# A hybrid decoder layer on eight cores: the order of four output-projection blocks, and a tap that includes one more column

## The chip, the cores and the metric

The program runs on all 8 cores of one Trainium2 chip. Each core computes 64 of the 512 prompt tokens and one of the 8 decode tokens, and reads every weight itself; the cores exchange nothing. The metric is device time in microseconds (us) of the slowest core.

## The reference, cut to what matters

The layer mixes tokens (pooling and dilated attention), projects the result with one matrix, and then runs a feed-forward part with a short causal convolution along the tokens:

```python
mix = (jax.nn.sigmoid(z_pool) * y_pool + jax.nn.sigmoid(z_att) * y_att) @ w_out
x = x + gate_m * rms_norm(mix, g_post_mix)

h = modulate(rms_norm(x, g_pre_ffn), shift_f, scale_f)
hu_ext = jnp.concatenate([conv_hist, h @ w_up], axis=1)
hc = b_conv
for j in range(CONV_W):              # CONV_W = 3
    hc = hc + hu_ext[:, j:j + T] * w_conv[j]
a, b = jnp.split(hc, 2, axis=-1)
ffn = (jax.nn.gelu(a, approximate=True) * b) @ w_down
x = x + gate_f * rms_norm(ffn, g_post_ffn)
```

`D_MODEL` is 1024 and `D_FF` is 2816, so `w_out` is 1024x1024, `w_up` 1024x5632 and `w_down` 2816x1024, all in float32. For the 64 prompt tokens of a core the convolution reads two tokens ahead of them (the halo). For the decode token the two older taps come from a stored state, so only the newest tap reads this step's projection.

## The kernel before, in words

**Tiles.** The tokens of a core stand in 67 rows: 2 halo, 64 own, 1 decode (`M = 67`; `OWN = 64`, `MO = 65`, `HALO = 2`). Every weight comes as blocks of 1 MB, 128x2048 float32 (`raw`). A product is done in three passes: ScalarE rounds a block to `w_hi` (L601), VectorE computes the rest `w_lo = raw - w_hi` (L815), and TensorE adds hi by hi, hi by lo and lo by hi (L1099, L1100, L1101 in `rows_times`). A block of `w_out` or `w_up` covers four of the eight 128-row tiles of the contraction and 512 columns, so it is 4 x 3 = 12 matmuls of 67x512.

**The order of the work.** `steps()` writes out one list, `STEPS`, and every engine walks through that same list and does its own share of each step in order. `("own", what, n, half)` is one weight block: columns `512 n` to `512 n + 511`, first or second half of the contraction. The loads that SyncE issues follow the same list (`LOADS`, L159 to L180), and so do the splits: `ahead(i)` (L455) lets ScalarE and VectorE split up to two blocks beyond the step they are at (`AHEAD` names the exceptions: none beyond for `("own", "out", 1, 1)`). Split `n` uses one of three `w_hi`/`w_lo` slots and waits until TensorE has used block `n - 3` (`slot_free`, L447).

**The output projection.** Its input `zt` is transposed in two halves by the steps `("mT", 0)` and `("mT", 1)`: TensorE transposes four 128-column tiles (L1333), ScalarE rounds them into `mT_hi` (L744, L745) and VectorE computes `mT_lo` (L1005, L1007). A block with `half == 0` needs the first half of `mT` only, one with `half == 1` needs the second: `freed(pe, ("mT", half))` at L1245. After the blocks of one `n` are done, ScalarE squares and sums the 512 columns (L755), and after the first of these it loads the table for the square root (L759). The step `norm` follows: two rounds of mean, root and scaling on VectorE and ScalarE (L831 to L1021). Then TensorE transposes the result (L1341) and the feed-forward part starts. While the norm runs, TensorE works on the two last blocks of the modulation (L1159).

**The feed-forward part.** There are 11 column blocks (`UPC`), each with two halves of `w_up`. For block n, TensorE does the two halves, ScalarE copies the result out (L777), TensorE transposes it (step `huT`, L1348), and the convolution is done in transposed form, tokens along the free axis. ScalarE does the newest tap with the bias for the 64 own columns (L785, 4 instructions). VectorE (step `conv`) does the decode token's newest tap on its own (L1057), waits for itself (`mine()`), adds the stored part `hsc` to it (L1059), and adds the two older taps for the 64 own columns (L1061 and L1066, 4 instructions each). GpSimd has computed `hsc` once at the start of the program: the two products of the stored state, their sum, and the bias (L580 to L585). Gelu (L793, ScalarE) and the gate product (L589 to L593, GpSimd) follow, and the 11 `down` blocks come after all `up` blocks in the list.

VectorE's order in this part, for each pair of `up` halves, is: split, split, `conv` of an earlier block. ScalarE's is: tap, split, copy, gelu, split.

The lines that the change touches: the list of the output blocks at L112, `hsc` at L583 to L585, ScalarE's tap at L785, VectorE's decode tap at L1057 and L1058.

Of the kernel before, what the change touches and what calls it, by code (L numbers as in the profile page):

```python
# [7 lines left out]
ALU = mybir.AluOpType  # L8
ACT = mybir.ActivationFunctionType
# [8 lines left out]
OWN = SEQ // CORES  # L18
HALO = 2
# [10 lines left out]
FT = FF // P  # L30
# [7 lines left out]
M = HALO + OWN + 1  # L38
# [6 lines left out]
MO = OWN + 1  # L45
# [29 lines left out]
V_WC, V_BC = 72, 72 + 3 * 2 * FT  # L75
# [3 lines left out]
def steps():  # L79


    s = [("stats",), ("ada", 0), ("fold", 0), ("ada", 2), ("fold", 2), ("h", 0), ("ada", 1), ("V", 1, 0), ("fold", 1), ("ada", 3), ("fold", 3), ("h", 1)]

    late, folds = [("adl", n, h) for n in range(EARLY, LATE) for h in range(2)], []
    k0, k1, k2 = [[("K", g, h) for h in range(2)] for g in range(NG)]
    v0, v1, v2 = [[("V", g, h) for h in range(2)] for g in range(NG)]
    q = [[("own", "q", n, h) for h in range(2)] for n in range(NG)]
    s += [("rest",), q[0][0], v1[1], q[0][1]]
    far = [q[1][0], ("qT", 0), q[1][1], v0[0], k0[0], ("qT", 1), k0[1], ("kN", 0), v0[1], *k1, *q[2], ("qT", 2), *k2, ("kN", 1), v2[0], ("kN", 2), v2[1]]
    far = [x for st in far for x in ((st, ("vf", st[1])) if st[0] == "V" and st[1] and st[2] else (st,))]  # L90
    s.insert(s.index(v1[1]) + 1, ("vf", 1))
    for st in far:
        s += [st, *folds]
        folds = []
        n = LATE_AFTER.get(st, 0)
        for x in late[:n]:
            s.append(x)
            if x[2]:
                folds.append(("fold", x[1]))
        late = late[n:]  # L100
    assert not late and not folds
    fill = [("own", "u", n, h) for n in range(2) for h in range(2)] + [("own", "z", n, h) for n in range(4) for h in range(2)]
    for p in range(PAIRS):
        a, b = 2 * p, 2 * p + 1
        s += [("scores", p), fill.pop(0), ("exp", a)]
        if p:
            s.append(("PV", a - 1))
        s += [fill.pop(0), ("exp", b), ("T", a), fill.pop(0) if p < PAIRS - 1 else ("pool",), ("T", b), ("PV", a)]
    s += [("map",), ("PV", NS - 1), fill.pop(0), ("oT",)]
    assert not fill  # L110
    s += [("own", "pp", 0, 0), ("own", "pp", 0, 1), ("own", "pa", 0, 0), ("own", "pp", 1, 0), ("own", "pp", 1, 1), ("mT", 0), ("own", "pa", 1, 0)]
    s += [("own", "out", 0, 0), ("mT", 1), ("own", "out", 0, 1), ("own", "out", 1, 0), ("own", "out", 1, 1)]  # L112

    s += [("norm",)] + [("ada", n) for n in range(LATE, NADA)] + [("hT2",)]
    after_first = {0: ("fold", LATE), 1: ("fold", LATE + 1)}

    main = [("own", "up", i, h) for i in range(UPC) for h in range(2)] + [("down", i) for i in range(UPC)]
    for i, st in enumerate(main):
        s.append(st)
        if i in after_first:  # L120
            s.append(after_first[i])
        for lag, kind in ((6, "gate"), (5, "gelu"), (3, "conv"), (2, "huT")):
            n, odd = divmod(i - lag, 2)
            if not odd and 0 <= n < UPC:
                s.append((kind, n))
    return s + [("end",)]
# [59 lines left out]
for s, (_, st) in enumerate(SUBS):  # L186
# [7 lines left out]
    b = min(allowed, key=lambda x: last_in.get(x, -1) if x < 6 or x in last_in else s - len(allowed))  # L194
# [93 lines left out]
def program(nc, ins, outs):  # L288
    with ExitStack() as ctx:
# [55 lines left out]
        vec, band = new("vec", [NVEC]), new("band", [4, M])  # L345
# [5 lines left out]
        conv_hist, hsc, hsc_t = new("conv_hist", [2, 2 * FT]), new("hsc", [2 * FT]), new("hsc_t", [2 * FT])  # L351
# [45 lines left out]
        hu, cv, gm = late("hu", [UPC, 512]), late("cv", [3, 4, MO]), late("gm", [3, 2, MO])  # L397
# [19 lines left out]
        tap2, gelud, gated, g_lod, hsc_ready = (sem(x) for x in ("tap2", "gelud", "gated", "g_lod", "hsc_ready"))  # L417
# [154 lines left out]
        @block.gpsimd  # L572
        def _(pool):
            mark, mine = stepper(pool, pool_step)
            pool.memset(ones[:, :], 1.0).then_inc(ones_set, 1)

            pool.wait_ge(misc_in, 32)
            pool.wait_ge(vec_in, 16)
            w = vec[:, V_WC:V_WC + 6 * FT].rearrange("p (j t) -> p j t", j=3)
            mark(pool.tensor_tensor(hsc_t[:, :], conv_hist[:, 0, :], w[:, 0, :], ALU.mult))  # L580
            mark(pool.tensor_tensor(hsc[:, :], conv_hist[:, 1, :], w[:, 1, :], ALU.mult))
            mine()
            mark(pool.tensor_tensor(hsc[:, :], hsc[:, :], hsc_t[:, :], ALU.add))  # L583
            mine()
            pool.tensor_tensor(hsc[:, :], hsc[:, :], vec[:, V_BC:V_BC + 2 * FT], ALU.add).then_inc(hsc_ready, 1)  # L585
            for n in range(UPC):
                pool.wait_ge(gelud, n + 1)
                g, c, at = gm[:, n % 3, :, :], cv[:, n % 3, 2:4, :], slice(2 * n, 2 * n + 2)
                mark(pool.tensor_tensor(gT_hi[:, at, :], g, c, ALU.mult))  # L589
                pool.tensor_tensor(g, g, c, ALU.mult).then_inc(gated, 1)  # L590
                mine()
                pool.wait_ge(gated, n + 1)
                pool.tensor_tensor(gT_lo[:, at, :], g, gT_hi[:, at, :].bitcast(F32), ALU.subtract).then_inc(g_lod, 1)  # L593

        @block.scalar
        def _(act):
# [15 lines left out]
            for i, st in enumerate(STEPS):  # L612
# [13 lines left out]
                if kind == "ada" or kind == "adl":  # L626
                    n = st[1]
                    if kind == "ada" or st[2]:
                        b = full(act, ("ada", n))
# [7 lines left out]
                if kind == "h":  # L637
# [4 lines left out]
                    for q in range(8 * p, 8 * p + 8):  # L642
                        c, k = PIECES[q]
# [8 lines left out]
                if kind == "K":  # L652
                    for t in range(2):
                        b = full(act, (*st, t, 0))
# [3 lines left out]
                if kind == "kN":  # L658
                    g = st[1]
                    b = full(act, st)  # L660
# [7 lines left out]
                if kind == "V" and st[2] == 1:  # L668
                    g = st[1]
                    if g:  # L670
                        b = full(act, ("V", g, 4))
# [3 lines left out]
                        for j in (0, 1):  # L675
                            b = full(act, ("V", g, j))
# [101 lines left out]
                if kind == "huT":  # L778
                    n = st[1]
                    b = tiles4(full(act, st))  # L780
                    if n >= 3:
                        act.wait_ge(gated, n - 2)
                    for j in range(4):
                        t = 4 * n + j
                        ins_ = act.activation(cv[:, n % 3, j, 0:OWN], b[:, j, HALO:HALO + OWN], ACT.Identity,  # L785
                                              bias=vec[:, V_BC + t:V_BC + t + 1], scale=vec[:, V_WC + 4 * FT + t:V_WC + 4 * FT + t + 1])
                        ins_.then_inc(tap2, 1)
                if kind == "gelu":
# [18 lines left out]
        def _(dve):  # L807
# [34 lines left out]
            for i, st in enumerate(STEPS):  # L842
# [204 lines left out]
                if kind == "conv":  # L1047
# [6 lines left out]
                    dve.wait_ge(tap2, 4 * n + 4)  # L1054
                    c = cv[:, n % 3, :, :]
                    t0 = V_WC + 4 * n
                    mark(dve.tensor_tensor(c[:, :, OWN:MO], b[:, :, M - 1:M], vec[:, t0 + 4 * FT:t0 + 4 * FT + 4].unsqueeze(2), ALU.mult))  # L1057
                    mine()  # L1058
                    mark(dve.tensor_tensor(c[:, :, OWN:MO], c[:, :, OWN:MO], hsc[:, 4 * n:4 * n + 4].unsqueeze(2), ALU.add))  # L1059
                    for j in range(4):  # L1060
                        mark(dve.scalar_tensor_tensor(c[:, j, 0:OWN], b[:, j, 1:1 + OWN], vec[:, t0 + 2 * FT + j:t0 + 2 * FT + j + 1], c[:, j, 0:OWN], ALU.mult, ALU.add))  # L1061
# [425 lines left out]
```

## Time and profile before

| what | us |
|---|---|
| median of the 2 runs shown (450.32 and 465.53) | 457.93 |
| the profiled execution's own time | 451.69 |
| its span on the slowest core (core 3) | 449.4 |
| spans of its other cores | 441.6 to 448.9 |
| TensorE busy on core 3 | 394.5 (88%) |
| VectorE busy | 268.5 (60%) |
| ScalarE busy | 233.8 (52%) |

The span runs from the first to the last instruction of a core; the profiled execution's own time is 2.3 us longer. A rise or fall of the span of the slowest core is read as the same rise or fall of the time. The busy shares are means over stages with different limits, so a stage is read by its own windows.

### The profile page before, as it was taken

Reading aid. Unit: us, or ns where it says so; the run is one execution under the profiler, and the core shown is the slowest. Engines: PE = TensorE matmul, PEld = TensorE weight load, DVE = VectorE, ACT = ScalarE, POOL = GpSimd, SP = SyncE. Lnnn points to the kernel's source line nnn. Section 1 sums busy time; section 2 is a strip of 40 time slices with the busy share of each in tenths; the row PEclk is TensorE's granted clock in tenths of the full one; section 3 lists DMA queues with packets and bytes.
Section 4 is the critical chain, followed back from the end, with each engine's and each line's share of the span. In section 5 each row is a group of like instructions: output and inputs, shape, how many; then the busy total and the mean of one; then the engine's idle time right before and its main releaser. Section 6 shows DMA issues by size and latency. Waiting matters only on the chain.

```text
span 449.4 us, 6136 instructions; the slowest of 8 cores (441.6 to 449.4 us)
## 1 busy us (share of the span) xinstructions
PE 394.5 (88%) x2360; PEld 264.8 (59%) x2360; DVE 268.5 (60%) x437; ACT 233.8 (52%) x288; POOL 36.0 (8%) x42
## 2 busy tenths in 40 slices
PE   0868989899998999999989989997939889899993
PEld 0634656586984788765755658763425555555551
DVE  1178463525215222224686875598469899999983
ACT  2435644534124212243828445664466898898751
POOL 0000000000000000000000000000000234433800
PEclk9956999999998999999999999998879999999997
DMA  7999499999999999994999999599999999999501
GB/s 193 323 341 312 155 243 253 310 275 273 296 285 270 308 303 282 251 293 169 284 253 279 278 262 343 192 312 315 341 319 340 357 327 306 316 333 328 192 2 24
DMA packets 17970, 121.73 MB, mean 271 GB/s; under 512 B 3035, under 2 KB 3419, under 8 KB 4723
## 3 DMA queue, kind: packets, MB, share of 16 engines
q1 hardware_dynamic: 17154, 119.75, 87.2%
q10 hardware_dynamic: 788, 1.60, 1.1%
q8 instruction: 19, 0.31, 0.3%
q14 instruction: 9, 0.07, 0.1%
HBM read 120.13 MB, written 12.28 MB: 295 GB/s over the span
## 4 chain that ended last, share of the span: by engine, by line
PE 51%; DVE 14%; DMA 13%; issue 9%; ACT 9%; SPq 2%; POOL 1%; ACTq 0%; DVEq 0%; POOLq 0%
PE bank L1196 10%; PE bank L1099 10%; PE bank L1101 9%; PE bank L1100 9%; DVE w_lo L815 6%; DMA raw<-in_w_v 5%; DMA raw<-in_w_ada 5%; ACT w_hi L601 4%; DMA raw<-in_w_q 3%; PE bank L1170 2%; PE bank L1269 2%; PE bank L1184 2%; PE bank L1295 1%; DVE cv L1061 1%; DVE S L948 1%
## 5 line engine op out<-in xcount | busy, mean ns | idle before, releaser
L815 DVE TENSOR_TENSOR w_lo<-raw,w_hi 128x2048 fp32r<-128x2048 f32 x73 | 166.8, 2296 | 101.6 <-ACT w_hi L601 101.3
L601 ACT ACTIVATE w_hi<-raw 128x2048 fp32r<-128x2048 f32 x73 | 139.6, 1915 | 67.6 <-DMA raw<-in_w_k 20.7
L1099 PE MATMUL bank<-w_hi,h_hi 128*67 128x512 f32 (+1 forms) x168 | 69.4, 413 | 11.3 <-DVE w_lo L815 8.4
L1101 PE MATMUL bank<-w_hi,h_lo 128*67 128x512 f32 (+1 forms) x168 | 66.9, 398 | 0.0
L1100 PE MATMUL bank<-w_lo,h_hi 128*67 128x512 f32 (+1 forms) x168 | 66.8, 398 | 0.0
L589 POOL TENSOR_TENSOR gT_hi<-gm,cv 128x130 fp32r<-128x130 f32 x11 | 21.5, 1951 | 341.3 <-ACT gm L793 341.3
L1099 PEld LDWEIGHTS bank<-w_hi,h_hi 128*67 128x67 f32 (+1 forms) x168 | 27.2, 162 | 31.5 <-issue 21.9
L1196 PE MATMUL bank<-h_hi,w_hi 128*128 128x258 f32 (+1 forms) x160 | 35.1, 284 | 0.0
L1196 PE MATMUL bank<-h_hi,w_lo 128*128 128x258 f32 (+1 forms) x160 | 34.8, 282 | 0.0
L1196 PE MATMUL bank<-h_lo,w_hi 128*128 128x258 f32 (+1 forms) x160 | 34.8, 282 | 0.0
L1101 PEld LDWEIGHTS bank<-w_hi,h_lo 128*67 128x67 f32 (+1 forms) x168 | 27.1, 161 | 12.5 <-issue 0.6
L1100 PEld LDWEIGHTS bank<-w_lo,h_hi 128*67 128x67 f32 (+1 forms) x168 | 27.2, 162 | 11.0 <-issue 1.2
L1099 PE MATMUL bank<-w_hi,own_hi 128*67 128x512 f32 (+1 forms) x72 | 29.5, 409 | 2.2 <-DVE kT L924 1.8
L1101 PE MATMUL bank<-w_hi,own_lo 128*67 128x512 f32 (+1 forms) x72 | 29.0, 402 | 0.0
L1100 PE MATMUL bank<-w_lo,own_hi 128*67 128x512 f32 (+1 forms) x72 | 28.8, 400 | 0.0
L1196 PEld LDWEIGHTS bank<-h_hi,w_hi 128*128 128x128 f32 x160 | 25.7, 189 | 1.9 <-issue 1.7
L1196 PEld LDWEIGHTS bank<-h_hi,w_lo 128*128 128x128 f32 x160 | 25.8, 189 | 0.0
L1196 PEld LDWEIGHTS bank<-h_lo,w_hi 128*128 128x128 f32 x160 | 25.7, 189 | 0.0
L636 ACT ACTIVATE ada_rows<-bank 128x512 f32<-128x512 f32 x12 | 7.0, 594 | 30.4 <-PE bank L1159 15.9
L948 DVE CUSTOM_DVE_ANT_0 S<-bank,mask 67x512 f32<-67x512 f32 (+2 forms) x32 | 16.9, 569 | 6.5 <-PE bank L1269 6.1
L1159 PE MATMUL bank<-raw,siluT 128*32 128x512 f32 x96 | 15.4, 752 | 5.6 <-DMA raw<-in_w_ada 5.6
L785 ACT ACTIVATE cv<-bank,vec 128x64 f32<-128x64 f32 x44 | 14.2, 404 | 11.5 <-PE bank L1348 11.5
(191 smaller groups left out, 531.9 us busy)
## 6 DMA issues: line engine op xcount, KB each, us to landing
raw<-in_w_ada SPq DMA_DIRECT2D x24, 1024.0 KB, 17.5
raw<-in_w_up SPq DMA_DIRECT2D x22, 1024.0 KB, 9.2
raw<-in_w_down SPq DMA_DIRECT2D x11, 1024.0 KB, 7.3
raw<-in_w_z SPq DMA_DIRECT2D x8, 1024.0 KB, 21.4
out_cache<-in_cache SPq DMA_DIRECT2D x18, 414.0 KB, 16.1
raw<-in_w_v SPq DMA_DIRECT2D x6, 1024.0 KB, 13.7
raw<-in_w_q SPq DMA_DIRECT2D x6, 1024.0 KB, 17.3
raw<-in_w_k SPq DMA_DIRECT2D x6, 1024.0 KB, 21.7
```

Of the source, the lines that this page charges most:

```text
L589: mark(pool.tensor_tensor(gT_hi[:, at, :], g, c, ALU.mult))
L601: act.activation(w_hi[n % SLOTS][:, :], raw[BUF[s]][:, :], ACT.Copy).then_inc(hi_act, 1)
L785: ins_ = act.activation(cv[:, n % 3, j, 0:OWN], b[:, j, HALO:HALO + OWN], ACT.Identity, bias=vec[:, V_BC + t:V_BC + t + 1], scale=vec[:, V ...
L815: dve.tensor_tensor(w_lo[n % SLOTS][:, :], raw[BUF[s]][:, :], w_hi[n % SLOTS][:, :].bitcast(F32), ALU.subtract).then_inc(lo_dve, 1)
L948: dve.tensor_tensor_reduce(S[0:M, e, lo:hi], b[0:M, 0:hi - lo], mask[0:M, lo:hi], -1.0, BIG, ALU.add, ALU.min, smax[0:M, e, c:c + 1]).then ...
L1099: pe.matmul(out, hi[:, kt, cols], a, start=first and j == 0, stop=False)
L1100: pe.matmul(out, hi[:, kt, cols], b, start=False, stop=False)
L1101: ins_ = pe.matmul(out, lo[:, kt, cols], a, start=False, stop=last and j == len(kts) - 1)
L1159: ins_ = pe.matmul(b[32 * (k % 4):32 * (k % 4) + 32, :], siluT[:, k, :], raw[BUF[s]][:, 512 * (k % 4):512 * (k % 4) + 512], start=k < 4, s ...
L1170: ins_ = pe.matmul(b[32 * k:32 * k + 32, :], siluT[:, 4 * h + k, :], raw[BUF[s]][:, 512 * k:512 * k + 512], start=h == 0, stop=h == 1)
L1184: ins_ = pe.matmul(b[:, 2 * j:2 * j + 2], ada_rows[:, ADA_SLOT[n], j * P:(j + 1) * P], fold[:, 0:2], start=True, stop=True)
L1196: last.append(pe.matmul(o[:, 0:cs.stop - cs.start], w, x[:, k, cs], start=k == 0 and j == 0, stop=k == KT - 1 and j == 2))
```

## The change

The two middle blocks of the output projection change places in the list: both blocks over the first four tiles come before the two over the last four. ScalarE's tap takes 65 columns in place of 64, so it includes the decode token's column with its bias. VectorE's instruction for that column and the wait behind it are gone, and GpSimd no longer adds the bias to `hsc`. The norm is left alone.

```diff
@@ -109,7 +109,7 @@
     s += [("own", "pp", 0, 0), ("own", "pp", 0, 1), ("own", "pa", 0, 0), ("own", "pp", 1, 0), ("own", "pp", 1, 1), ("mT", 0), ("own", "pa", 1, 0)]
-    s += [("own", "out", 0, 0), ("mT", 1), ("own", "out", 0, 1), ("own", "out", 1, 0), ("own", "out", 1, 1)]
+    s += [("own", "out", 0, 0), ("mT", 1), ("own", "out", 1, 0), ("own", "out", 0, 1), ("own", "out", 1, 1)]
@@ -580,9 +580,7 @@
             mine()
-            mark(pool.tensor_tensor(hsc[:, :], hsc[:, :], hsc_t[:, :], ALU.add))
-            mine()
-            pool.tensor_tensor(hsc[:, :], hsc[:, :], vec[:, V_BC:V_BC + 2 * FT], ALU.add).then_inc(hsc_ready, 1)
+            pool.tensor_tensor(hsc[:, :], hsc[:, :], hsc_t[:, :], ALU.add).then_inc(hsc_ready, 1)
@@ -782,7 +780,7 @@
-                        ins_ = act.activation(cv[:, n % 3, j, 0:OWN], b[:, j, HALO:HALO + OWN], ACT.Identity,
+                        ins_ = act.activation(cv[:, n % 3, j, 0:MO], b[:, j, HALO:HALO + MO], ACT.Identity,
@@ -1054,8 +1052,6 @@
                     t0 = V_WC + 4 * n
-                    mark(dve.tensor_tensor(c[:, :, OWN:MO], b[:, :, M - 1:M], vec[:, t0 + 4 * FT:t0 + 4 * FT + 4].unsqueeze(2), ALU.mult))
-                    mine()
                     mark(dve.tensor_tensor(c[:, :, OWN:MO], c[:, :, OWN:MO], hsc[:, 4 * n:4 * n + 4].unsqueeze(2), ALU.add))
```

## Rows read from the trace of the kernel before

**Rows 1.** The page, span in 40 slices: granted TensorE clock in tenths.
```profile
PEclk9956999999998999999999999998879999999997
```

**Rows 2.** Windows, core 3: PE, PEld, DVE, ACT, POOL busy, clock, DMA.
```profile
308.91:311.57 2.66, 0.44 (x5) 0.30 (x5) 2.57 (x3) 1.05 (x3) 0.00 (x0) 0.80 1.00 330
311.57:317.32 5.75, 5.75 (x14) 3.19 (x15) 2.29 (x1) 1.65 (x2) 0.00 (x0) 0.50 0.98 301
...
351.90:419.60 67.70, 61.30 (x288) 35.45 (x287) 66.41 (x131) 56.48 (x81) 28.23 (x30) 1.00 0.98 325
419.60:440.24 20.64, 19.70 (x86) 11.39 (x85) 16.39 (x8) 11.93 (x9) 6.32 (x3) 1.00 0.12 48
```

**Rows 3.** Timeline, output projection, core 3: start, us, engine, work, [idle before <-releaser].
```profile
305.28 0.42 PE L1099 MATMUL bank<-w_hi,mT_hi 128*67 128x512 f32 x1 [0.33 <-issue]
...
307.84 0.40 PE L1101 MATMUL bank<-w_hi,mT_lo 128*67 128x512 f32 x1
...
308.69 2.28 DVE L815 TENSOR_TENSOR w_lo<-raw,w_hi 128x2048 fp32r<-128x2048 f32 x1
...
308.91 0.44 PE L1333 MATMUL bank<-ident,zt 67*128 67x67 f32 x4 [0.68 <-DVE zt L999]
...
309.77 1.10 ACTq L749 DMA_DIRECT2D brows_f<-in_g_rows  x1
310.89 0.42 DVE L1005 SCALAR_TENSOR_TENSOR mT_lo<-bank,mT_hi 128x260 fp32r<-128x260 f32 x1
...
311.57 0.69 PE L1099 MATMUL bank<-w_hi,mT_hi 128*67 128x512 f32 x1 [2.21 <-DVE mT_lo L1007]
...
312.92 2.29 DVE L815 TENSOR_TENSOR w_lo<-raw,w_hi 128x2048 fp32r<-128x2048 f32 x1 [1.41 <-ACT w_hi L601]
...
317.69 1.28 ACT L759 ACT_TABLE_LOAD   x1
...
322.76 0.59 ACT L755 ACTIVATE xn_rows<-bank 67x512 f32<-67x512 f32 x1 [1.76 <-PE bank L1101]
```

**Rows 4.** Timeline, feed-forward part, core 3, two pairs of `up` halves.
```profile
367.12 4.48 DVE L815 TENSOR_TENSOR w_lo<-raw,w_hi 128x2048 fp32r<-128x2048 f32 x2
...
369.55 0.42 PE L1099 MATMUL bank<-w_hi,h_hi 128*67 128x512 f32 x1 [0.70 <-DVE w_lo L815]
...
371.52 0.16 DVE L1057 TENSOR_TENSOR cv<-bank,vec 128x4 f32<-128x4 f32 x1
371.71 0.19 DVE L1059 TENSOR_TENSOR cv<-cv,hsc 128x4 f32<-128x4 f32 x1
...
373.61 4.62 DVE L815 TENSOR_TENSOR w_lo<-raw,w_hi 128x2048 fp32r<-128x2048 f32 x2
...
373.97 1.92 ACT L601 ACTIVATE w_hi<-raw 128x2048 fp32r<-128x2048 f32 x1
...
382.65 0.42 PE L1099 MATMUL bank<-w_hi,h_hi 128*67 128x512 f32 x1 [0.62 <-DVE w_lo L815]
```

**Rows 5.** DMA, the load of the third output block, issued at 284.26: us to landing.
```profile
raw<-in_w_out SPq DMA_DIRECT2D x1, 1024.0 KB, 13.4
```

**Rows 6.** Windows, first `up` matmul to last convolution tap: core 0, core 3.
```profile
331.96:418.21 86.25, 79.82 (x355) 45.83 (x356) 80.87 (x141) 69.83 (x93) 28.24 (x30) 0.97 0.99 324
...
334.58:419.68 85.10, 78.70 (x355) 45.36 (x356) 80.61 (x141) 69.83 (x93) 28.23 (x30) 0.98 0.98 328
```

**Rows 7.** The tile `cv`, core 3: ns min/median/max, first and last start.
```profile
L785 ACT ACTIVATE cv<-bank,vec x44: 396/404/413, 346.6 to 413.1; 128x64 f32<-128x64 f32 x44
...
L1057 DVE TENSOR_TENSOR cv<-bank,vec x11: 155/156/159, 351.9 to 417.5; 128x4 f32<-128x4 f32 x11
```

**Rows 8.** Waits from 334 to 430, the one of ScalarE's splits: us, times, longest.
```profile
ACT w_hi L601 <- PE bank L1101: 4.1, 4, 1.2
```

**Rows 9.** DMA, the first `w_up` load, issued at 297.92: us to landing.
```profile
raw<-in_w_up SPq DMA_DIRECT2D x1, 1024.0 KB, 13.6
```

**Rows 10.** Chain that ended last, its longest load: start, us, what.
```profile
56.55 24.42 DMA raw<-in_w_v
```

## The prediction, made before the changed kernel ran

> **What bounds the kernel now.** I read the page first. Its row of the granted clock shows where TensorE works below full speed: at the start, and in three slices near three quarters of the span [rows 1]. That is the end of the output projection and the start of the feed-forward part. The windows show it in size: from 308.91 to 311.57 TensorE is busy 0.44 of 2.66 us, and in the 5.75 us after it the granted clock is 0.50, which is 1.2 of 2.4 GHz [rows 2]. In the long stretch of the feed-forward part (351.90 to 419.60) the clock is 1.00, VectorE is busy 66.41 of 67.70 us and TensorE 61.30, so VectorE limits there; in the last 20.64 us TensorE is busy 19.70 and limits [rows 2].
>
> The timeline then says what each stage waits for. In the output projection, TensorE finishes its first block at 308.24 (307.84 + 0.40), idles 0.68 until it can transpose the second half, and then 2.21 until `mT_lo` is there. `mT_lo` is late because VectorE runs a split from 308.69 first [rows 3]. From 311.57 the matmuls are slow, and the squares of the last block start at 322.76; everything up to the feed-forward part hangs on them. In the feed-forward part each pair of `up` halves has TensorE wait for a split on VectorE (0.70 and 0.62 us in two of them) [rows 4].
>
> **The order of the blocks.** The second block, (1,0), now needs only the first half of `mT`, so it starts when the transposes are out: 308.91 + 0.44 = 309.35. Its own split takes the second place, which was done before 308.69, where VectorE starts the next. In the first block 11 matmul starts take 307.84 - 305.28 = 2.56 us, 0.233 each, 2.79 for 12 [rows 3]. At that pace (1,0) runs to 312.14. The third, (0,1), needs `mT_lo`, which is done at about 311.5 (310.89 + 0.42 and its small second part), and the split of 308.69, so it doesn't wait: to 314.93. The fourth is what is late next: its split ends at 312.92 + 2.29 = 315.21, as before, because ScalarE gets to its half only behind the issue of a transfer that holds its queue for 1.10 us from 309.77 [rows 3]. In the feed-forward part a matmul starts 0.15 after the split it waits for (two 2.28 splits from 367.12 give 369.40, the matmul 369.55) [rows 4]. So the fourth block runs from 315.36, its last matmul ends 2.56 + 0.40 later at 318.32, and the squares start at 318.36 in place of 322.76: **4.4 us** less.
>
> About half of that is the wait, the rest the clock: 36 matmuls at 0.233 are 8.4 us, and took 11.1 before. I take the clock to stay at 1.00, because the idles that remain (0.68, and 0.43 before the fourth block) are of the size of those in the feed-forward part, where TensorE idles 67.70 - 61.30 = 6.4 us in some ten pairs at a clock of 1.00 [rows 2, 4]. If it falls all the same, as before from 310.5 on and for 6.8 us (the 5.75 and, for a mean of 0.80 over 2.66 us, 1.06 ahead of it [rows 2]), 21 or 22 matmuls are done by 317.3 (5 at full pace, 16 at 0.43) and the other 14 need 3.3: the end is near 320.7 and the gain 2.1. Above, the stage can't save more than 4.8: that is all of it without the last wait. Both ends are kept.
>
> What moves along: ScalarE now splits the first `up` block before it squares the first half of the columns. That split costs 1.9 from 312.9 and ends at 314.8 [rows 3, 4], before the columns are done at 315.1; squares (0.8 with the read of their sum), table load (1.28) and its seed then end near 317.4, still ahead of 318.36 [rows 3]. On SyncE's queue the small load of `x_rows` comes ahead of the third block's weights and not behind it: its weights, issued at 284.26, landed 13.4 later at 297.7 [rows 5] and go out some 2 us later now. VectorE takes its share of that split at 308.69, so ScalarE must have begun by 306.8 [rows 3, 4]: 9 us of cover. I cost both at nothing; without its cover the first would hold the norm back by what it is late, and the second the third block. The modulation's two blocks on TensorE move with the end; behind them stand 4 us of idle.
>
> The norm is unchanged and so comes 4.4 us earlier as a whole. Behind it the clock is low once more, and that stretch needn't keep its length: on core 0 first `up` matmul to last tap took 86.25 us, on core 3 85.10, at granted means of 0.97 and 0.98 [rows 6]. So an unlucky position costs up to 1.15, a lucky one nothing; I take the middle, **0.5 lost**.
>
> **The decode column.** Removed are 11 VectorE instructions of 0.156 us with a wait for themselves; the next starts 371.71 - 371.52 = 0.19 later, so 11 x 0.19 = 2.1 us of VectorE's time [rows 4, 7]. All of it would be on the path if VectorE alone set the pace. Two loops compete. VectorE alone: two splits without a wait, 371.52 - 367.12 = 4.40, and a convolution, 373.61 - 371.52 = 2.09, are 6.49 per pair. The other goes through ScalarE: split, `up` block, transpose, tap, ScalarE's half of a split (373.97 to 375.89), VectorE's second split, convolution, first split. It is closed after two pairs, 382.65 - 369.55 = 13.10, or 6.55 per pair [rows 4]. That the second split waits for ScalarE shows in the pair of splits from 373.61, 4.62 long where an undisturbed one has 4.48: the second starts at 373.61 + 4.62 - 2.28 = 375.95, just behind ScalarE's 375.89. The mean pair is (417.5 - 351.9) / 10 = 6.56 [rows 7]: the second loop binds. It holds one convolution in two pairs, so it falls to 12.91, 6.455 per pair; VectorE alone would be at 6.30. Ten pairs at 0.105 and a part of the last convolution make **1.1 us** less. The ends are 2.1 above and 0 below; below nothing I see no mechanism but the tap's width. For that, 404 ns for 64 columns give at most 6.3 ns for a further one, 44 x 6.3 = 0.28 us in all, if none of the 404 ns were fixed [rows 7]. A split of 2048 columns in 1.92 us, 0.94 ns a column [rows 4], puts it at 0.04, and I take 0.
>
> The rest, from 419.60, is TensorE's, released by the split that follows the last convolution, so what is saved by then stays saved [rows 2]. GpSimd's bias addition came once, before any of this; nothing waited for it: 0.
>
> **The sum.** 451.69 (the profiled execution) - 4.4 - 1.1 + 0.5 = **446.7 us**, 1.1% less. The runs shown lie at 450.32 and 465.53 with a median of 457.93, so the profile stands near the lower; I forecast against it.
>
> **The rivals.** *The clock falls all the same.* For it: the gaps don't vanish, one of 0.68 remains. Against: the feed-forward part keeps its clock with idles like it. Gain 2.1 in place of 4.4: 449.0. The Trainium skill, "TensorE: Matmul & The Clock Gate", section "A second HAM failure mode: psum-queue depth-cycling", tells of a kernel whose short idles between groups of matmuls made the clock go up and down; by that this rival would win, while the 1.00 of the long stretch [rows 2] is against it.
>
> *VectorE's time counts in full.* For it: 98% busy in the stretch. Against: the 4.62 of every second pair of splits. All 2.1: 445.7. The Trainium skill, "Perfetto Trace Analysis", section "Identifying the Most-Contended Engine", takes occupancy as the measure for the vector engine and says to improve the fullest engine first; by that rule alone this rival holds.
>
> *The convolution gives nothing*, because ScalarE's part of the loop takes back in waits what VectorE saves. For it: the second loop binds already. Against: one convolution in two pairs lies in that loop too. 451.69 - 4.4 + 0.5 = 447.8.
>
> *The loads take it back.* Feed-forward weights of 2 MB per pair already move at 325 GB/s [rows 2]; if the earlier start uses up their lead, the pace is that of the transfers and the end is where it was: 451.7. Against: ScalarE's splits wait 4.1 us in that part, all for TensorE and none for a load [rows 8].
>
> *Slower: ScalarE stuck behind a load.* The split of the first `up` block is now ahead of both squares in ScalarE's order. Its load is issued at 297.92 and landed 13.6 later, at 311.5 [rows 9]. Behind it come 1.9 of split, 0.8 of squares and 1.5 of table, 4.3 with small gaps, so it delays the norm from a landing at 314.1 on, and makes the kernel slower from 319.1, 21.2 us after the issue (322.76 + 1.1 - 0.5 - 4.3). The longest load on the chain took 24.42 [rows 10]: that would land at 322.3, the last squares start at 326.6, 3.8 after those of before, and the time is 451.69 + 3.8 - 1.1 + 0.5 = 454.9.
>
> **How the numbers follow.** Forecast 0.55; clock falls 0.15; full VectorE gain 0.12; no convolution gain 0.09; loads 0.05; stuck ScalarE 0.04. The forecast's own range is 444.8 to 448.2 (4.8 and 2.1 saved and no second loss; no convolution gain and 0.9 lost). The range for all is 442.5 to 453: down by what executions differ (450.32 against 451.69) and a clock that does better than I think, up past the loads. About 2% can be told from no change by a measurement here; 2% less is 442.7 and needs everything at its best end and more, 0.07; 2% more is 460.7, beyond every case, 0.03 for what I don't see; within, 0.90.
>
> **What would show it.** Right: the second block starts within half a microsecond of the transposes, no 2.21 idle, a granted clock of 1.00 from there to the last block, a wait of 0.2 to 0.5 before the fourth block, the squares 13.1 after the first output matmul (17.5 before); the mean pair at 6.45 to 6.46 with splits that still wait for ScalarE in part. Wrong: a window at 0.50 among the four blocks, a pair at 6.37 or at 6.56, ScalarE idle for a load before the squares, or splits of `up` blocks that wait for loads.

## The result, and the profile after

The changed kernel took 447.52 us in the median of 11 runs, the kernel before 451.61 in the median of 10 beside it. The ratio is 0.9922, with a 95% interval of 0.9905 to 0.9939: some 3.5 us less, within 2% but clear of no change. The medians are over all runs, while every ratio in this document leaves out the runs (three of the 11 and four of the 10 here) in which one die was slower at a lower granted clock. The profiled execution took 447.18 us, with a span of 444.9 on its slowest core, core 7; the forecast was 446.7. The forecast's own difference, 5.0 from 451.69, would have been a ratio of 0.989, just outside the interval.

The change moves the line numbers: what was L1099 to L1101 is now L1095 to L1097, the split L815 is L813, the addition of `hsc`, L1059 before, is L1055, and the first of the two older taps, L1061 before, is L1057.

The stages of the slowest cores (core 3 before, core 7 after), each from one start in the timeline to the next, show where the time went:

| stage | before | after | difference | the prediction's term |
|---|---|---|---|---|
| program start to first output matmul | 305.28 | 304.75 | -0.53 | 0 |
| to the squares of the last block | 17.48 | 12.72 | -4.76 | -4.4 |
| to the norm's transposes | 7.88 | 7.87 | -0.01 | 0 |
| to the first convolution | 21.26 | 22.32 | +1.06 | +0.5 |
| eleven convolutions with the pairs between them | 67.70 | 67.53 | -0.17 | -1.1 |
| to the end of the span | 29.80 | 29.71 | -0.09 | 0 |
| sum | 449.40 | 444.90 | -4.50 | -5.0 |

The first row lies ahead of the output blocks: their first matmul starts between 298.6 and 305.3 on the cores before and between 298.4 and 304.8 after, so its -0.53 is no more than what the cores of one execution differ by.

The page's row of the granted clock, after, 40 slices; it answers to [rows 1]:

```profile
PEclk9955999999999999999999999999959999999997
```

The dip of three slices has become one slice. The windows of core 7 after tell which (stretch, length, busy time and instructions of PE, PEld, DVE, ACT and POOL, granted clock, DMA share, GB/s): the four output blocks, the low stretch, the norm's transposes to the first convolution, and the convolutions.

```profile
304.75:317.48 12.73, 11.94 (x56) 6.69 (x60) 10.58 (x8) 8.02 (x10) 0.00 (x0) 1.00 1.00 322
324.28:334.52 10.24, 6.12 (x20) 3.77 (x21) 7.77 (x23) 6.57 (x8) 0.00 (x0) 0.50 0.99 324
...
325.34:347.66 22.32, 19.26 (x77) 11.14 (x78) 17.45 (x26) 15.18 (x17) 0.00 (x0) 0.79 0.99 328
...
347.66:413.10 65.44, 59.20 (x279) 34.20 (x278) 64.58 (x111) 55.32 (x80) 26.92 (x28) 1.00 1.00 341
```

The windows of core 3 before, its transposes to the first convolution:

```profile
330.64:351.88 21.24, 18.37 (x76) 10.66 (x77) 17.33 (x26) 15.15 (x17) 0.00 (x0) 0.84 0.99 331
```

The output blocks run at a clock of 1.00, where 5.75 us of them ran at 0.50 before [rows 2]. The low stretch behind the norm is still there, and it is longer: 10.24 us.

The timeline of the output projection, core 7 after (start, us, engine, work, idle before and its releaser):

```profile
304.75 0.42 PE L1095 MATMUL bank<-w_hi,mT_hi 128*67 128x512 f32 x1 [0.35 <-issue]
...
308.38 0.44 PE L1329 MATMUL bank<-ident,zt 67*128 67x67 f32 x4 [0.67 <-DVE zt L997]
...
308.63 0.42 PE L1095 MATMUL bank<-w_hi,mT_hi 128*67 128x512 f32 x1
...
309.24 0.73 ACTq L747 DMA_DIRECT2D brows_f<-in_g_rows  x1
...
310.36 0.42 DVE L1003 SCALAR_TENSOR_TENSOR mT_lo<-bank,mT_hi 128x260 fp32r<-128x260 f32 x1
...
312.02 4.49 DVE L813 TENSOR_TENSOR w_lo<-raw,w_hi 128x2048 fp32r<-128x2048 f32 x2 [1.04 <-ACT w_hi L599]
...
314.46 0.42 PE L1095 MATMUL bank<-w_hi,mT_hi 128*67 128x512 f32 x1
...
317.47 0.59 ACT L753 ACTIVATE xn_rows<-bank 67x512 f32<-67x512 f32 x1 [0.89 <-PE bank L1097]
```

Read it beside [rows 3]. The matmul at 308.63 is the first of block (1,0): it has no idle time before it, where 2.21 us stood. `mT_lo` comes as late as before (310.36, 1.98 behind the transposes), but now the 12 matmuls of (1,0) lie ahead of the block that needs it. The fourth block starts at 314.46, when the first of the two splits from 312.02 is done; the third ended at 314.35, so 0.11 us of waiting is left there.

The tile `cv` on core 7 after (ns minimum, median, maximum; first and last start), which answers to [rows 7]:

```profile
L783 ACT ACTIVATE cv<-bank,vec x44: 396/407/417, 342.3 to 408.6; 128x65 f32<-128x65 f32 x44
...
L1055 DVE TENSOR_TENSOR cv<-cv,hsc x11: 157/381/432, 347.7 to 413.1; 128x4 f32<-128x4 f32 x11
...
L587 POOL TENSOR_TENSOR gT_hi<-gm,cv x11: 1577/1903/2344, 351.9 to 416.2; 128x130 fp32r<-128x130 f32 x11
```

ScalarE's tap takes 407 ns for 65 columns, 404 for 64 [rows 7]. L1057 of before is gone, but the addition that followed it, 0.19 us in [rows 4], has a median of 0.381. Before, on core 3, it was half that:

```profile
L1059 DVE TENSOR_TENSOR cv<-cv,hsc x11: 167/189/243, 352.1 to 417.7; 128x4 f32<-128x4 f32 x11
```

The mean pair is (413.1 - 347.7) / 10 = 6.54 us, against 6.56. The pieces around one convolution of core 7 after show where VectorE's time stayed:

```profile
365.53 1.91 POOL L587 TENSOR_TENSOR gT_hi<-gm,cv 128x130 fp32r<-128x130 f32 x1 [3.54 <-ACT gm L791]
367.08 0.38 DVE L1055 TENSOR_TENSOR cv<-cv,hsc 128x4 f32<-128x4 f32 x1
367.38 0.85 DVE L1057 SCALAR_TENSOR_TENSOR cv<-bank,vec,cv 128x64 f32<-128x64 f32 x4
367.40 0.41 POOL L588 TENSOR_TENSOR gm<-gm,cv 128x130 f32<-128x130 f32 x1
...
347.66 0.16 DVE L1055 TENSOR_TENSOR cv<-cv,hsc 128x4 f32<-128x4 f32 x1
```

GpSimd's first gate product (L587) ends at 367.44, and the addition ends at 367.46. The first convolution, at 347.66, comes before GpSimd has any product, and there the same addition takes 0.16. Core 3 before, GpSimd at the convolution of [rows 4]:

```profile
369.96 1.91 POOL L589 TENSOR_TENSOR gT_hi<-gm,cv 128x130 fp32r<-128x130 f32 x1 [3.55 <-ACT gm L793]
371.84 0.41 POOL L590 TENSOR_TENSOR gm<-gm,cv 128x130 f32<-128x130 f32 x1
```

There the product ends at 371.87, and the addition at 371.71 + 0.19 = 371.90. In both traces the addition ends 0.02 to 0.03 us behind the product in all ten convolutions that have one. From the first instruction behind the split to the first older tap both kernels take 0.30 us (371.52 to 371.82 before, 367.08 to 367.38 after). The removed instruction lay beside this wait.

### The profile page after: what moved, and what is told of

It reads as the page before. It is cut to its first block, busy times and chain, and to the rows that moved or that the text cites. A ratio compares the mean times of both kernels' runs of the same rounds, so it can differ in the third digit from the quotient of the medians.

```text
span 444.9 us, 6124 instructions; the slowest of 8 cores (438.1 to 444.9 us)
## 1 busy us (share of the span) xinstructions
PE 394.4 (89%) x2360; PEld 265.6 (60%) x2360; DVE 268.7 (60%) x426; ACT 233.5 (52%) x288; POOL 35.6 (8%) x41
## 4 chain that ended last, share of the span: by engine, by line
PE 55%; DVE 15%; ACT 9%; DMA 9%; issue 8%; SPq 1%; POOL 1%; ACTq 0%; DVEq 0%; POOLq 0%
PE bank L1095 11%; PE bank L1096 11%; PE bank L1097 11%; PE bank L1192 10%; DVE w_lo L813 7%; DMA raw<-in_w_ada 5%; ACT w_hi L599 5%; DMA raw<-in_w_q 2%; PE bank L1166 2%; PE bank L1291 2%; PE bank L1265 2%; PE bank L1180 2%; DMA raw<-in_w_v 2%; DVE cv L1057 1%; DVE S L946 1%
## 5 line engine op out<-in xcount | busy, mean ns | idle before, releaser
L813 DVE TENSOR_TENSOR w_lo<-raw,w_hi 128x2048 fp32r<-128x2048 f32 x73 | 166.7, 2296 | 96.2 <-ACT w_hi L599 95.9
L1095 PE MATMUL bank<-w_hi,h_hi 128*67 128x512 f32 (+1 forms) x168 | 70.9, 422 | 10.7 <-DVE w_lo L813 7.7
L1097 PE MATMUL bank<-w_hi,h_lo 128*67 128x512 f32 (+1 forms) x168 | 68.2, 406 | 0.0
L1096 PE MATMUL bank<-w_lo,h_hi 128*67 128x512 f32 (+1 forms) x168 | 68.2, 406 | 0.0
L587 POOL TENSOR_TENSOR gT_hi<-gm,cv 128x130 fp32r<-128x130 f32 x11 | 21.3, 1936 | 336.8 <-ACT gm L791 336.8
L1095 PEld LDWEIGHTS bank<-w_hi,h_hi 128*67 128x67 f32 (+1 forms) x168 | 28.0, 166 | 30.9 <-issue 21.1
L1097 PEld LDWEIGHTS bank<-w_hi,h_lo 128*67 128x67 f32 (+1 forms) x168 | 27.9, 166 | 12.9 <-issue 0.8
L1096 PEld LDWEIGHTS bank<-w_lo,h_hi 128*67 128x67 f32 (+1 forms) x168 | 28.1, 167 | 11.3 <-issue 1.4
L1095 PE MATMUL bank<-w_hi,own_hi 128*67 128x512 f32 (+1 forms) x72 | 29.0, 403 | 0.8 <-DVE kT L922 0.6
L1097 PE MATMUL bank<-w_hi,own_lo 128*67 128x512 f32 (+1 forms) x72 | 28.3, 393 | 0.0
L783 ACT ACTIVATE cv<-bank,vec 128x65 f32<-128x65 f32 x44 | 14.3, 406 | 11.4 <-PE bank L1344 11.4
```

Source lines behind the costliest of these rows:

```text
L783: ins_ = act.activation(cv[:, n % 3, j, 0:MO], b[:, j, HALO:HALO + MO], ACT.Identity, bias=vec[:, V_BC + t:V_BC + t + 1], scale=vec[:, V_W ...
L813: dve.tensor_tensor(w_lo[n % SLOTS][:, :], raw[BUF[s]][:, :], w_hi[n % SLOTS][:, :].bitcast(F32), ALU.subtract).then_inc(lo_dve, 1)
L1095: pe.matmul(out, hi[:, kt, cols], a, start=first and j == 0, stop=False)
L1096: pe.matmul(out, hi[:, kt, cols], b, start=False, stop=False)
L1097: ins_ = pe.matmul(out, lo[:, kt, cols], a, start=False, stop=last and j == len(kts) - 1)
```

## The experiments

**The theories.** *For the missing gain of the convolution*: the addition reads two SBUF tiles, `cv` and `hsc`, and GpSimd's product also reads SBUF. VectorE's split, which reads two SBUF tiles as well, keeps the product out until it ends; then the product, queued first, runs for its last part, and the addition waits for it. The removed L1057 reads PSUM, so it could run meanwhile: it cost nothing. Rivals: whichever instruction comes first behind a split takes longer; or ScalarE's part of the loop takes the gain back, as the prediction had it. *For the order*: the wait and the clock each carry about half. Rivals: one of them carries all, or the decode column has a share in it.

**The two parts of the change alone.** `e1_order_only` is the kernel before with the new list:

```diff
-    s += [("own", "out", 0, 0), ("mT", 1), ("own", "out", 0, 1), ("own", "out", 1, 0), ("own", "out", 1, 1)]
+    s += [("own", "out", 0, 0), ("mT", 1), ("own", "out", 1, 0), ("own", "out", 0, 1), ("own", "out", 1, 1)]
```

> The new order of the output blocks alone, with the convolution of before. New theory (port): the removed instruction lay wholly under a wait for GpSimd's product, so the order carries the whole gain: ratio to before 0.992 to 0.993, the windows from the first output matmul to the last squares 12.5 to 13.2 us (17.5 before), a mean pair of 6.56 us. Theory of the prediction (the convolution gives 1.1 us): the ratio is about 0.0024 higher than that of the whole change, 0.9945 to 0.995.

Measured: 446.09 against 449.76, ratio 0.9916 (0.9893 to 0.9939). The windows of its slowest core, core 4 (output blocks; first to last convolution):

```profile
303.11:315.66 12.55, 11.88 (x56) 6.69 (x60) 10.68 (x8) 8.02 (x9) 0.00 (x0) 1.00 1.01 315
346.20:411.83 65.63, 59.20 (x279) 34.24 (x278) 64.43 (x122) 55.31 (x80) 27.11 (x28) 1.00 1.00 340
```

The order alone gives the whole gain: 12.55 us for the output blocks at a clock of 1.00, and an unchanged pair of 6.56.

`e2_conv_only` is the changed kernel with the old list:

```diff
-    s += [("own", "out", 0, 0), ("mT", 1), ("own", "out", 1, 0), ("own", "out", 0, 1), ("own", "out", 1, 1)]
+    s += [("own", "out", 0, 0), ("mT", 1), ("own", "out", 0, 1), ("own", "out", 1, 0), ("own", "out", 1, 1)]
```

> The convolution's change alone, with the order of before. New theory (port): VectorE's add, now the first instruction of the convolution, takes 0.38 us in place of 0.19 in 10 of 11 convolutions and ends within 0.03 us of the end of GpSimd's first product each time; mean pair 6.54, ratio 0.999 to 1.000. Theory of the prediction: mean pair 6.455, ratio 0.9976. Third theory (the first VectorE instruction behind a split is always late by 0.2 us): the same add of 0.38, but also in the first convolution, where GpSimd does nothing yet.

Measured: 449.85 against 449.76, ratio 1.000 (0.9985 to 1.0015). The decode column is worth nothing that can be measured in the time. Its additions, core 6:

```profile
L1055 DVE TENSOR_TENSOR cv<-cv,hsc x11: 157/378/432, 351.1 to 416.5; 128x4 f32<-128x4 f32 x11
```

The 157 is again the first convolution, which also comes first behind a split, but with GpSimd idle. That speaks against the rival that the place behind a split costs the time.

**Taking the addition out of GpSimd's way.** `e3_add_late` is the changed kernel with the addition behind the first four older taps, which read PSUM and one SBUF tile:

```diff
-                    mark(dve.tensor_tensor(c[:, :, OWN:MO], c[:, :, OWN:MO], hsc[:, 4 * n:4 * n + 4].unsqueeze(2), ALU.add))
...
+                    mark(dve.tensor_tensor(c[:, :, OWN:MO], c[:, :, OWN:MO], hsc[:, 4 * n:4 * n + 4].unsqueeze(2), ALU.add))
                     mine()
```

> The whole change, and VectorE's add of the stored part moved behind the first four tap instructions, which read one tensor of SBUF each and one of PSUM. New theory (port): the add is then past the end of GpSimd's product and takes 0.16 to 0.19 us; the first taps start at once behind the split; a convolution takes about 1.95 us in place of 2.17, and by the loop through ScalarE the mean pair falls from 6.54 to 6.44 to 6.46: 0.9 to 1.1 us less than the whole change, ratio to before 0.9895 to 0.990. Third theory: the first tap takes over the 0.2 us, nothing changes against the whole change, 0.992.

Measured: 445.37 against 449.76, ratio 0.9895 (0.9866 to 0.9924). The timeline of VectorE and GpSimd on core 0:

```profile
359.70 2.29 DVE L813 TENSOR_TENSOR w_lo<-raw,w_hi 128x2048 fp32r<-128x2048 f32 x1 [0.25 <-ACT w_hi L599]
361.91 0.85 DVE L1056 SCALAR_TENSOR_TENSOR cv<-bank,vec,cv 128x64 f32<-128x64 f32 x4
362.68 0.15 DVE L1057 TENSOR_TENSOR cv<-cv,hsc 128x4 f32<-128x4 f32 x1
...
363.77 4.49 DVE L813 TENSOR_TENSOR w_lo<-raw,w_hi 128x2048 fp32r<-128x2048 f32 x2
...
360.41 1.91 POOL L587 TENSOR_TENSOR gT_hi<-gm,cv 128x130 fp32r<-128x130 f32 x1 [3.77 <-ACT gm L791]
```

The addition takes 0.15, the taps start when the split ends, and a convolution is 363.77 - 361.91 = 1.86 long, where it was 2.09 in both kernels. From the first to the last convolution it is 64.4 us on all cores, 1.0 less than after: 6.44 per pair. The 0.23 that each convolution loses come back as 0.10 per pair, and VectorE now waits 0.25 for ScalarE ahead of the second split of every second pair: the loop through ScalarE sets the pace, as the prediction had it. The ratios of this kernel and of the changed one overlap in their intervals, so this microsecond is shown by the traces and not by the times alone.

`e4_no_product` leaves the addition in its place and takes GpSimd's reads away; it leaves out the gate product (GpSimd writes zeros), so the feed-forward part adds nothing:

```diff
-                mark(pool.tensor_tensor(gT_hi[:, at, :], g, c, ALU.mult))
-                pool.tensor_tensor(g, g, c, ALU.mult).then_inc(gated, 1)
+                mark(pool.memset(gT_hi[:, at, :].bitcast(F32), 0.0))
+                pool.memset(gT_lo[:, at, 0:1].bitcast(F32), 0.0).then_inc(gated, 1)
...
-                pool.tensor_tensor(gT_lo[:, at, :], g, gT_hi[:, at, :].bitcast(F32), ALU.subtract).then_inc(g_lod, 1)
+                pool.memset(gT_lo[:, at, :].bitcast(F32), 0.0).then_inc(g_lod, 1)
```

> The whole change, with GpSimd's gate products left out: it writes zeros in their place and reads nothing, so the down projection multiplies zeros. New theory (port): the add takes 0.16 us in all 11 convolutions, where it stands, and the mean pair falls to 6.44 to 6.46, as where the add is moved. Third theory: the add stays at 0.38 us and the mean pair at 6.54. Zeros may also ease TensorE's load in the last part, so the pairs are read and not the time alone.

Measured: 445.18 against 449.76, ratio 0.9893 (0.9873 to 0.9913). Its additions, core 5:

```profile
L1055 DVE TENSOR_TENSOR cv<-cv,hsc x11: 159/159/162, 346.6 to 411.0; 128x4 f32<-128x4 f32 x11
```

All eleven are short though each stands first behind a split, and the first to the last convolution takes 64.42. The zero that stands in the product's place runs beside the split:

```profile
357.25 2.29 DVE L813 TENSOR_TENSOR w_lo<-raw,w_hi 128x2048 fp32r<-128x2048 f32 x1 [0.25 <-ACT w_hi L599]
357.93 0.21 POOL L587 MEMSET gT_hi<- 128x130 f32 x1 [6.52 <-ACT gm L791]
```

So it is GpSimd's product that makes the addition long, and neither its place nor ScalarE. That it is the product's reading, and not another side of that instruction, fits the 0.21 of an instruction that only writes, but the edit took both away. The zeros don't ease the last part: from the start of the last tap to the end of the span it takes 29.96 us, and 29.87 in `e3_add_late` (core 0).

**Wait or clock.** `e5_warm_wait` is the kernel before, with nine matmuls that nobody reads put into its wait between the output blocks:

```diff
+                    if j:
+                        freed(pe, ("mT", 0))
+                        for _ in range(9):
+                            pe.matmul(bank[6][0:M, 0:6 * MU], own_hi[:, 0, 0:M], own_hi[:, 0:6, :], start=True, stop=True)
```

> The kernel before, with 9 matmuls of 492 columns into a free PSUM bank behind the second transposes, where TensorE waits 2.2 us for the second half of mT; their result is read by nobody. It takes the clock's part of the old stage away and leaves the wait. Theory: the granted clock stays at 1.00, the 36 matmuls behind the wait take 8.4 us in place of 11.1, the stage falls from 17.5 to 14.8 us on the cores with the long slow stretch, and the wait itself (about 2.2 us) is the rest of what the new order saved; ratio 0.994 to 0.996 if the second slow stretch stays as it is. Rival (the clock falls for another reason than the idle time, as the total load of the die): the clock still goes to 0.50 and the stage stays at 17.5.

Measured: 447.88 against 450.17, ratio 0.9958 (0.994 to 0.9975). The windows of core 1 (output blocks; transposes and wait; the later low stretch):

```profile
302.88:317.77 14.89, 14.02 (x65) 7.91 (x69) 9.93 (x8) 8.02 (x10) 0.00 (x0) 1.00 1.00 319
306.51:309.16 2.65, 2.42 (x13) 1.37 (x14) 2.56 (x3) 0.58 (x3) 0.00 (x0) 1.00 1.00 322
324.25:334.49 10.24, 5.79 (x19) 3.56 (x20) 7.73 (x24) 6.89 (x8) 0.00 (x0) 0.50 1.00 335
```

With the wait in place but filled, the clock stays at 1.00 and the stage takes 14.89 in place of 17.48: 2.6 us are the clock's. From there to the 12.55 of `e1_order_only` are 2.3 us, the wait's. The two of the prediction, 2.7 and about half, are shown apart. In the time 1.9 us show. The later low stretch is 10.24 long here and on four other cores; whether that gives back a part of the 2.6 isn't shown.

**The second low stretch.** `e6_warm_norm` is `e3_add_late` with 14 matmuls that nobody reads ahead of the norm's transposes and 11 behind them:

```diff
+                    freed(pe, ("mT", 1))
+                    for _ in range(14):
+                        pe.matmul(bank[7][0:M, 0:6 * MU], own_hi[:, 0, 0:M], own_hi[:, 0:6, :], start=True, stop=True)
...
+                    for _ in range(11):
+                        pe.matmul(bank[7][0:M, 0:6 * MU], own_hi[:, 0, 0:M], own_hi[:, 0:6, :], start=True, stop=True)
```

> The version with the add moved, and 14 such matmuls ahead of and 11 behind the transposes between norm and feed-forward part, where TensorE idles 4.3 and 2.9 us. Theory (the second slow stretch costs time): the clock stays at 1.00 there, from the norm's transposes to the first up matmul 3.9 us (4.19 before), from there to the first convolution 16.5 to 17.0 (18.2 to 19.1 with the add moved); 1.2 to 2.0 us less than without them, ratio to before 0.985 to 0.987. Rival (VectorE's splits set the pace of that start anyway): under 0.3 us.

Measured: ratio 0.9884 (0.9856 to 0.9913) against 0.9895 for `e3_add_late`: by the times alone no difference. In the trace the low stretch is gone on all cores, and from the transposes to the addition of the first convolution all of them take 21.22 to 21.25 us, where `e3_add_late` took 22.2 to 23.3. So the gain of 0.9 to 2.1 us is shown by the traces and not by the times, where the intervals overlap. The wait before the fourth output block is still there on some cores (1.36 us on core 7, none on core 5). Core 5, the slowest, transposes to addition:

```profile
326.38:347.62 21.24, 20.08 (x94) 11.50 (x95) 18.15 (x30) 15.40 (x18) 0.00 (x0) 1.00 0.99 340
```

**The wait before the fourth block.** It differs from core to core. Core 4 of the changed kernel:

```profile
304.42 1.72 ACTq L747 DMA_DIRECT2D brows_f<-in_g_rows  x1
306.24 3.72 ACT L599 ACTIVATE w_hi<-raw 128x2048 fp32r<-128x2048 f32 x2 [1.74 <-issue]
...
310.63 0.42 PE L1095 MATMUL bank<-w_hi,mT_hi 128*67 128x512 f32 x1 [1.06 <-DVE w_lo L813]
```

The issue of the second gate-row transfer holds ScalarE for 1.72 us here and 0.73 on core 7. `e7_rows_later` is `e3_add_late` with both transfers issued in the norm, behind ScalarE's first root:

```diff
-                    if j:
-                        act.dma_start(brows[0:PADROWS, :, :], gate_rows(2)).then_inc(brow_in, 16)
-                        act.dma_start(brows_f[0:PADROWS, :, :], gate_rows(3)).then_inc(browf_in, 16)
...
+                    act.dma_start(brows[0:PADROWS, :, :], gate_rows(2)).then_inc(brow_in, 16)
+                    act.dma_start(brows_f[0:PADROWS, :, :], gate_rows(3)).then_inc(browf_in, 16)
```

> The version with the add moved, and ScalarE's two transfers of the gate rows issued in the norm, behind its root, and not behind the second transposes, where they hold up the split of the fourth output block. Theory: the split starts about 0.9 us earlier, the wait ahead of the fourth block (0.0 to 0.9 us, by core) is gone and the stage is 12.4 to 12.5 us on every core; 0 to 0.7 us less on the slowest core. Rival: ScalarE waits there for a weight slot or a load and the wait stays.

Measured: 444.39 against 450.17, ratio 0.9878 (0.985 to 0.9906). All cores take 12.42 to 12.46 us for the output blocks, and none waits before the fourth. By the times alone it isn't told apart from `e3_add_late`. On core 3 of it the issues stand where ScalarE waits anyway:

```profile
315.63 0.20 ACT L607 ACTIVATE nrm<-nrm 67x1 f32<-67x1 f32 x1 [0.47 <-DVE nrm L829]
315.64 0.34 ACTq L756 DMA_DIRECT2D brows<-in_g_rows  x1
316.01 0.76 ACTq L757 DMA_DIRECT2D brows_f<-in_g_rows  x1
318.13 0.63 ACT L762 ACTIVATE xn_rows<-x_rows 67x512 f32<-67x512 f32 x1 [2.30 <-DVE x_rows L1012]
```

**All together.** `e8_all` has the edits of `e3_add_late`, `e6_warm_norm` and `e7_rows_later`, each as shown above.

> The two edits together, on the version with the add moved. If both theories hold, 1.4 to 2.5 us less than with the add moved alone: ratio to before 0.984 to 0.987.

Measured: 442.53 against 450.17, ratio 0.9846 (0.983 to 0.9863): faster than the kernel before, and than the changed one, whose interval against that kernel is 0.9905 to 0.9939. The windows of core 3, its slowest (output blocks; transposes to the first addition; first to last addition):

```profile
303.88:316.30 12.42, 11.74 (x56) 6.75 (x60) 10.68 (x8) 8.04 (x10) 0.00 (x0) 1.00 0.99 334
324.18:345.41 21.23, 20.07 (x94) 11.52 (x95) 18.13 (x31) 15.44 (x19) 0.00 (x0) 1.00 1.00 342
345.41:409.80 64.39, 59.33 (x277) 34.18 (x276) 62.51 (x112) 54.97 (x80) 27.57 (x29) 1.00 0.99 343
```

## Why the prediction came out as it did

**The order of the blocks: right in mechanism, 0.4 too small.** The second block starts with the transposes, the 2.21 is gone, the clock stays at 1.00 and the squares start at 12.72, predicted 13.1. The step that was mis-sized is the fourth block's start. It was carried over "as before" behind an issue of 1.10 us; that issue took 0.73 on core 7, and the fourth block began 0.37 earlier, counted from the first (314.46 - 304.75 = 9.71, predicted 315.36 - 305.28 = 10.08). The forecast wait of 0.43 was 0.11 on core 7, 0.56 to 1.06 on cores 2, 4 and 6, and none on cores 0, 1 and 3: the prediction took from one core one value of a duration that spreads from 0.52 to 1.72 over the cores after.

**The rival that the clock falls all the same: refuted.** All eight cores stay at 1.00 in the four blocks, with a wait of 0.67 and, on core 4, one of 1.06 among them. `e5_warm_wait` shows that the low clock cost 2.6 us there. The Trainium skill, "TensorE: Matmul & The Clock Gate", section "A second HAM failure mode: psum-queue depth-cycling", tells of a clock that goes up and down with short idles between groups of matmuls; by that this rival would have won, and these rows are against it.

**The second low stretch: right in sign, larger.** 0.5 was taken as the middle of 0 to 1.15. On the slowest cores the loss is 1.06, and in the median over all cores 0.8. The stretch is 10.24 us long on six of eight cores after, and on one of eight before, where the others have 6.8. In these 16 traces all seven long stretches begin ahead of the norm's transposes and all nine short ones behind them (before, core 3: 330.98, with the transposes at 330.64; after, core 7: 324.28 and 325.34). But the new order isn't what makes it long: `e2_conv_only` and `e5_warm_wait`, which keep the old order, have the long one on five of eight cores each, and a median over the cores of 22.3 to 22.4 us from the transposes to the first convolution, where it is 22.1 after and 21.3 before. So the 1.06 is no more than executions with the old order differ by. What sets the start of the stretch isn't settled by these runs.

**The decode column: this step failed.** The prediction said that 11 removed instructions free "11 x 0.19 = 2.1 us of VectorE's time", and priced only how much of that reaches the path. They free 0.19 once, in the first convolution, where the older taps start 0.08 behind the split after (347.66 to 347.74) and 0.27 before (351.90 to 352.17). In the other ten they free nothing, because the next instruction waits for GpSimd up to the same moment: measured, 0.17 less in the whole part. What the prediction overlooked is [rows 4] themselves, read as work: the addition ended with a wait, some 0.02 of its 0.19 (it takes 0.167 in the first convolution, where GpSimd has no product yet), and no idle time stood beside it. The row to look at was GpSimd's in the same stretch, which ends 0.03 before the addition does. The pair came to 6.54, near the 6.56 that the prediction named as a sign of being wrong.

The Trainium skill, "SBUF — State Buffer", section "SBUF: two separate sides", says that VectorE and GpSimd share a pair of ports as an exclusive lock: a VectorE instruction with two SBUF inputs and a GpSimd instruction that reads SBUF don't run together, and the one that starts first holds the ports for its whole length. The traces agree: the product takes 1.9 us beside a split, while its companion of the same shape behind it takes 0.41, and the addition takes 0.38 beside the product and 0.16 without it.

**The loop through ScalarE: right.** It was tested by the edits that do free VectorE: 0.23 per convolution gave 0.10 per pair (6.54 to 6.44, predicted 6.455). So the rival "the convolution gives nothing", 447.8, had the right size for the wrong reason, since ScalarE took nothing back. The rival that VectorE's time counts in full (pair at 6.37) is refuted by `e3_add_late` and `e4_no_product`: VectorE then waits 0.25 for ScalarE.

**The tap's width and the loads: nothing, as said.** 65 columns have a median of 407 ns here, 64 had 404. None of ScalarE's splits on core 7 waits for a load from 304 to 420; the 0.76 before its split in the four blocks is the issue of the transfer.

That the sum came within 0.5 us of the profiled 447.18 is partly luck, because misses cancel: 0.4 more from the order, 0.5 from an earlier start that nobody predicted and 0.1 from the last part, against 0.6 more lost to the clock and 0.9 not gained in the convolution.

## What to carry to other kernels

Before an instruction is priced as removed, ask what the next one on its engine waits for: a short instruction that takes longer than its form takes elsewhere in the trace, or that ends each time just behind one of another engine, can be a wait in the guise of work, and taking out what lies ahead of it then gains nothing. Put the VectorE instructions that read two SBUF tiles away from the moment at which GpSimd has one queued behind a long split, and those that read PSUM in front. When a stage moves, price a low-clock stretch behind it by both of its lengths in the traces, and over several executions: here it was long on one of eight cores in one of them, and on five in another with the same order (`e2_conv_only`).

## What the hardware showed that was not expected

A wait of VectorE for GpSimd, or of GpSimd for VectorE, stands in the profile as busy time: in the windows VectorE is busy 64.58 of 65.44 us after, though about 0.22 of each of ten convolutions is waiting. GpSimd's product of 128x130 took 1.9 us beside the split, and its companion of the same shape an instruction later, with 0.41, is the sign of it.

The issue of one and the same small transfer on ScalarE's queue took 0.73 us on core 7 and 1.72 on core 4 of the changed kernel, and ScalarE's next split began only behind it. Moved into the norm (`e7_rows_later`, `e8_all`) it took 0.44 to 0.76 on all 16 cores; why isn't shown.

Matmuls that nobody reads, put into a wait, shortened a stage by keeping the granted clock at 1.00: nine of them by 2.6 us, and 25 around the norm's transposes by 0.9 to 2.1 us from there to the addition of the first convolution, the latter by the traces alone.
